# Expert loop of a mixer and MoE block: block stores from ScalarE's queue instead of GpSimd's, and weight loads that wait for earlier ones to arrive

**Profiler page.** The page is one execution under the profiler, slowest core; times in us unless marked ns, Lnnn a source line. Parts: engine busy times, 40 slices in busy tenths (PEclk is TensorE's granted clock), DMA queues, the critical chain, the costliest instruction groups (busy, mean ns, idle before and its releaser), DMA issues.

```text
span 1329.6 us, 35569 instructions
## 1 busy us (share of the span) xinstructions
PE 1134.2 (85%) x15274; PEld 757.9 (57%) x15275; DVE 626.9 (47%) x1540; ACT 230.9 (17%) x463; POOL 218.5 (16%) x294
## 2 busy tenths in 40 slices
PE   5899999989999999899993688888888788788644
PEld 2435455545555555554553677777777677577522
DVE  4647477715666666547968222222222222122138
ACT  1200022223444444211212000000000000000013
POOL 0000100020000001100000233323332233222245
PEclk9998899989999999799985899999999999999868
DMA  8957340040000002403329989999999999999994
GB/s 315 330 194 276 111 167 1 1 158 0 1 0 1 1 1 64 158 22 117 136 79 383 349 317 362 397 401 390 403 402 401 403 402 402 402 403 401 403 354 178
DMA packets 102303, 308.70 MB, mean 232 GB/s; under 512 B 17474, under 2 KB 18914, under 8 KB 102132
## 3 DMA queue, kind: packets, MB, share of 16 engines
q1 hardware_dynamic: 74224, 255.86, 50.1%
q0 software_dynamic: 19040, 35.66, 7.5%
q10 hardware_dynamic: 8996, 16.61, 3.5%
HBM read 279.66 MB, written 28.33 MB: 232 GB/s over the span
## 4 chain that ended last, share of the span: by engine, by line
PE 69%; DVE 14%; DMA 9%; issue 4%; ACT 3%; ACTq 1%; DVEq 0%; POOL 0%; POOLq 0%
PE ps L1622 19%; PE ps L1332 14%; PE ps L1633 10%; PE ps L1564 6%; DMA area<-in_w 4%; PE ps L1465 4%; PE ps L1413 3%; PE ps L1493 2%; DMA ring<-in_w 2%; PE ps L1298 2%; DVE area L1201 1%; DVE ones L1199 1%; PE ps L1447 1%; DVE small L907 1%; DMA ring<-in_ada_w 1%
## 5 line engine op out<-in xcount | busy, mean ns | idle before, releaser
L1332 PE MATMUL ps<-hx,ring 128*128 128x512 f32 x544 | 263.8, 625 | 5.0 <-DVE hx L863 4.2
L1622 PE MATMUL ps<-ring,keep 128*32 128x128 f32 x5248 | 156.5, 278 | 11.7 <-DVE keep L1192 7.6
L1332 PEld LDWEIGHTS ps<-hx,ring 128*128 128x128 f32 x544 | 101.7, 199 | 109.5 <-issue 108.6
L1622 PEld LDWEIGHTS ps<-ring,keep 128*32 128x32 f32 x5248 | 149.4, 112 | 20.5 <-issue 13.7
L1199 DVE TENSOR_TENSOR ones<-mean,ps 128x64 f32<-128x64 f32 x156 | 31.4, 201 | 266.6 <-PE ps L1622 266.6
L1633 PE MATMUL ps<-ring,area 128*32 128x256 f32 x1312 | 81.0, 387 | 37.9 <-DVE area L1201 35.0
L743 ACT ACTIVATE mean<-ps 128x128 f32<-128x128 f32 x78 | 21.7, 278 | 513.2 <-PE ps L1622 513.2
L1633 PE MATMUL ps<-area 128*32 128x256 f32 x1184 | 74.5, 390 | 38.5 <-DVE area L1201 29.8
L1564 PE MATMUL ps<-ring 128*128 128x512 f32 x192 | 86.1, 606 | 1.4 <-DVE area L1104 1.4
L1633 PEld LDWEIGHTS ps<-ring,area 128*32 128x32 f32 x1312 | 46.6, 111 | 63.3 <-issue 49.1
L1413 PEld LDWEIGHTS ps<-area 128*128 128x128 f32 x448 | 59.0, 196 | 40.2 <-DVE area L933 21.3
(11 more groups left out here) (270 smaller groups left out, 1475.3 us busy)
## 6 DMA issues: line engine op xcount, KB each, us to landing
ring<-in_w SPq DMA_DIRECT2D x48, 2048.0 KB, 25.4
area<-in_w SPq DMA_DIRECT2D x32, 2048.0 KB, 25.4
hx<-in_w SPq DMA_DIRECT2D x16, 2048.0 KB, 25.4
ring<-in_ada_w SPq DMA_DIRECT2D x12, 2048.0 KB, 10.1
ring<-in_w_in SPq DMA_DIRECT2D x5, 2048.0 KB, 11.3
y_d<-area POOLq DMA_DIRECT2D x52, 128.0 KB, 7.3
y_d<-area POOLq DMA_DIRECT2D x8, 512.0 KB, 13.3
area<-in_x ACTq DMA_DIRECT2D x8, 512.0 KB, 4.0
```

The lines of the kernel that those rows point to most:

```text
L1332: last = M(bank(z % 2), lhsT=stationary[:, k], rhs=hT[:, k, half * HALF:(half + 1) * HALF], start=(k == 0), stop=(k == KD - 1))
L1622: last = M(o[g * BLK:(g + 1) * BLK, 0:P], lhsT=xT[:, k * BLK:(k + 1) * BLK], rhs=W[:, k, g * P:(g + 1) * P], start=(k == 0), stop=(k == KD ...
```

**Starting point.**

- median of 3 runs: 1331.34 us (1331.32 to 1331.57)
- profiled execution, own time: 1331.32 us
- its span: 1329.6 us
- PE busy: 1134.2 us (85%)
- DVE busy: 626.9 us (47%)
- ACT busy: 230.9 us (17%)
- POOL busy: 218.5 us (16%)
- DMA, whole span: 308.70 MB, mean 232 GB/s
- 1000 to 1250 us: PE busy 205.63 us, DMA share 1.03, 402 GB/s

**Task.**

```python
def _hier_moe(h, w_group, b_group, w_sub, b_sub, w1, w3, w2):
    xt = h.reshape(T, D)
    # group = top 1 of 4, then top 2 of its 8 experts -> eid, weights
    ...
    # tokens are sorted by expert and padded to whole blocks
    xb = x_pad[slot_tok].reshape(n_blocks, EXPERT_BLOCK, D)

    def expert_block(args):
        xblk, e = args
        hid = jax.nn.silu(xblk @ w1[e]) * (xblk @ w3[e])
        return hid @ w2[e]

    yb = lax.map(expert_block, (xb, blk_e)).reshape(P, D)
    out = jnp.zeros((T + 1, D), h.dtype).at[slot_tok].add(yb * slot_w[:, None])[:T]
```

**Modification.** The store of a block is issued by ScalarE, behind the silu of the same block, where GpSimd issued it before. GpSimd's loop now only gathers. All eight clearing stores signal on `y_cleared`, and VectorE gives `y_out` its first count. SyncE waits, before it orders `w1` and `w3` of a set, until `w3` of the set before has arrived, and before it orders `w2`, until `w1` of the same set has arrived.

```diff
-            def load_expert(b, p):
+            def load_expert(b, p, turn):
                 e = sp.value_load(orderi[0:1, bass.ds(p, 1)], min_val=0, max_val=NE - 1)
                 last = sp.value_load(bendi[0:1, bass.ds(p - SETS, 1)], min_val=1, max_val=MAX_BLOCKS)
+                sp.wait_ge(w3_in[b - 1], turn * 16 + (16 if b else 0))
                 sp.wait_ge(up_done, last)
                 load_gate_up(b, bass.ds(e, 1))
+                sp.wait_ge(w1_in[b], turn * 16 + 16)
                 sp.wait_ge(y_done, last)
                 load_down(b, bass.ds(e, 1))
 
             with sp.Fori(1, NE // SETS) as i:
                 for b in range(SETS):
-                    load_expert(b, i * SETS + b)
+                    load_expert(b, i * SETS + b, i)
...
             for n in range(NT):
-                cleared = y_cleared if n < NT - TURN else y_out[n - NT + TURN]
-                pool.dma_start(y_d[(NT + NT + n) * P:(NT + NT + n + 1) * P, :], xin[0]).then_inc(cleared, 16)
+                pool.dma_start(y_d[(NT + NT + n) * P:(NT + NT + n + 1) * P, :], xin[0]).then_inc(y_cleared, 16)
...
-            pool.wait_ge(y_cleared, 16 * (NT - TURN))
-            for s in range(TURN):
-                pool.wait_ge(y_out[s], 16)
...
                     gather(s)
-                    pool.wait_ge(y_scaled, j * TURN + s + 2)
-                    pool.dma_start(y_d[bass.ds(j * (TURN * BLK) + s * BLK, BLK), :].rearrange("r (q c) -> q r c", q=Q4),
-                                   yo[s]).then_inc(y_out[s], 16)
...
             act.dma_start(g1, ln1_g.broadcast_to([P, D])).then_inc(norm_in, 16)
-            act.wait_ge(y_cleared, 16 * (NT - TURN))
-            for s in range(TURN):
-                act.wait_ge(y_out[s], 16)
+            act.wait_ge(y_cleared, 16 * NT)
...
                     act.wait_ge(gate_done, j * TURN + s + 1)
                     nc.scalar.activation(sl, bank(2)[:, 0:P], ACT.Silu).then_inc(silu_out, 1)
+                    act.wait_ge(y_scaled, j * TURN + s + 2)
+                    act.dma_start(y_d[bass.ds(j * (TURN * BLK) + s * BLK, BLK), :].rearrange("r (q c) -> q r c", q=Q4),
+                                  yo[s]).then_inc(y_out[s], 16)
...
             dve.sem_inc(y_scaled, 1)
+            for s in range(TURN):
+                dve.sem_inc(y_out[s], 16)
```

**Predicted.** TensorE often sets the pace until about 1084 us, then the weight stream. About 3 us from the last store, perhaps 0.5 of issue, under 1 for other stores and 0 for waits gave 3 to 4 us less: 1327.5 us (1321 to 1336).

**After the run.** Change in run time: +5.3%.

| | before | after |
|---|---|---|
| median of 3 runs | 1331.34 us | 1402.44 us (1400.69 to 1402.57) |
| ratio, 95% interval | | 1.0529 [1.0508, 1.055] |
| profiled execution, own time | 1331.32 us | 1398.71 us |
| its span | 1329.6 us | 1396.6 us |
| 1000 to 1250 us: PE busy, DMA share, GB/s | 205.63 us, 1.03, 402 | 186.27 us, 0.94, 356 |

The kernel became 5.3% slower, 71 us. The DMA view of the changed kernel from 1030 to 1180 us (the same stretch as the earlier trace rows) has 353 GB/s where 403 were moved, with holes in the row of rates. Columns of the queues: packets, MB, share of 16 engines.

A forecast was written before the change was run, and what follows sets the result against it.

The forecast's parts named there:

- The first step: Last store, on the path to the end: in ScalarE's queue it saves about 3 us, perhaps 0.5 us of issue.
- The second step: Other 77 stores of the expert loop: bytes stay; for roughly 25 in the saturated 180 us, under 1 us difference.
- The third step: SyncE's two waits on arrivals: the next load should be queued before the engines run dry, so 0 us.
- The rival named for "slower": After 1084 us, engines finishing apart idle 0.4 us at some 25 wait openings: 10 us, giving 1338 us; chance slower 0.24.

**Why the prediction was wrong.**

**The outcome.** A time of 1327.5 us (1321 to 1336) was forecast, and 1402.44 was measured. The cause is the access pattern of the moved store, not the engine that issues it and not the new waits. Its outermost dimension has 4 groups, and in ScalarE's queue only as many DMA engines take part as there are groups. Four engines carry 32 packets of 1 KB per block each, where an even spread gives every engine 8.

Four runs show it. With the store moved and SyncE's waits left out the kernel took 1402.8 us. With the waits added and the store left with GpSimd it took 1330.85. With everything as in the change, but the 128 pieces of 1 KB written one behind the other (the even store below), it took 1327.09. That even store without the waits took 1329.07. Stores in 8 and in 2 groups then set the size of the loss:

| outer groups of the store | entries per store in the semaphore's record | 1 KB packets of a block on each engine at work | time, us | over the even store, us | extra packets x 78 blocks x 46 ns |
|---|---|---|---|---|---|
| 128 pieces in order | up to 16 (some are missing) | 8 | 1327.09 | | |
| 8 | 9 | 16 | 1352.12 | 25 | 29 |
| 4, the change | 5 | 32 | 1402.44 | 75 | 86 |
| 2 | 3 | 64 | 1530.06 (one run) | 203 | 201 |

The even store and the change are from different sets of runs, in which the kernel before took 1332.85 and 1331.34 us.

The count of entries is one more than the groups in the three uneven stores. For this the Trainium skill, page "DMA: Bandwidth & Descriptors", section "Why a DMA increments its semaphore by 16 and not by 1", has the rule. A transfer issued by ScalarE or SyncE runs on the largest number of engines up to 16 that divides the slowest dimension of both patterns (of size above 1), and the issuing sequencer writes the missing counts at once. By that rule 4 groups beside 128 partitions mean 4 engines and one more entry, and 8 and 2 groups mean 9 and 3 entries. The traces agree at all three: in the change the first of the five entries comes 1.0 to 1.3 us after the start of the order, and the last 13.5 us after it (median).

The traces do not name the engines, but the weight transfers count those that are late. These are the medians, in us after the first entry, of the complete transfers from 800 us on:

| kernel | 8th entry | 9th | 12th | 13th | 14th | 15th | 16th |
|---|---|---|---|---|---|---|---|
| before | 1.1 | 1.2 | 1.5 | 1.7 | 1.8 | 1.9 | 2.4 |
| waits alone | 0.6 | 1.0 | 1.4 | 1.6 | 1.6 | 1.6 | 1.9 |
| even store, with the waits | 0.3 | 0.3 | 0.4 | 0.5 | 0.5 | 0.6 | 0.9 |
| 8 groups | 0.3 | 2.5 | 3.5 | 3.6 | 3.8 | 4.0 | 4.2 |
| 4 groups, the change | 0.2 | 0.3 | 0.5 | 4.5 | 4.8 | 5.5 | 6.0 |
| 4 groups, without the waits | 0.2 | 0.3 | 0.5 | 15.0 | 16.0 | 16.5 | 16.6 |
| 2 groups | 0.2 | 0.3 | 0.4 | 0.4 | 0.6 | 5.4 | 6.0 |

Eight, four and two engines are late, as many as the store has groups.

**How four engines slow all.** Each 2 MB weight transfer is shared by all 16 and has landed only when the last has its part. From 1030 to 1180 us a load packet took 168 ns (84.6% of 16 x 150 us, divided by 12101 packets). Three transfers give each engine 96 such packets, 16.1 us. The 2.44 blocks of an expert (78 / 32) bring each of the four 78 store packets of 45 ns, 3.5 us, and the gathers' queue has 4.5% of the time, 0.9 us. The sum, an estimate, is 20.5 us per expert for the four. With the even store a load packet took 158 ns (92.0%, 13990 packets): 15.1 us, 0.9 for the 20 store packets of 45 ns on each engine and 0.9 for the gathers, 16.9 us. So 2.6 us of the difference are the store packets and 1.0 is the slower load packet, which no run explains. In the changed kernel SyncE's orders for one expert after the other stood 20.6, 20.0 and 18.6 us apart, and with the even store 16.9, 17.3 and 16.7:

```profile
1142.27 0.92 SPq L365 DMA_DIRECT2D area<-in_w  x2
1155.88 0.37 SPq L368 DMA_DIRECT2D area<-in_w  x1
1162.85 0.93 SPq L365 DMA_DIRECT2D ring<-in_w  x2
1176.14 0.37 SPq L368 DMA_DIRECT2D ring<-in_w  x1
1182.82 0.93 SPq L365 DMA_DIRECT2D ring<-in_w  x2
1195.55 0.37 SPq L368 DMA_DIRECT2D ring<-in_w  x1
1201.37 0.92 SPq L365 DMA_DIRECT2D hx<-in_w  x2
```

Those are the changed kernel's orders (start us, us, line, what). The same in the kernel with the even store:

```profile
1116.23 0.93 SPq L365 DMA_DIRECT2D ring<-in_w  x2
...
1133.09 0.93 SPq L365 DMA_DIRECT2D ring<-in_w  x2
...
1150.35 0.95 SPq L365 DMA_DIRECT2D hx<-in_w  x2
...
1167.00 0.92 SPq L365 DMA_DIRECT2D area<-in_w  x2
```

TensorE's clock was not the cause. Its mean granted clock from 1000 to 1250 us was 0.97 before, 0.88 after the change and 0.97 with the even store. It was still 1.00 from 1080 to 1135 us, where the DMA engines already moved only 354 GB/s. The end of the loop hangs on weight landings.

**The first step, the last store saves 3 us.** It took GpSimd's 7.3 us for 128 KB and ScalarE's 4.0 us for 512 KB of `x` as properties of the two queues. But those `x` loads stand at 551 to 658 us, where the DMA share was 0.26, and the stores beside a full stream of weights. And the `x` load has 128 rows outermost, the store 4 groups. As changed, the last store took 10.20 us to land where GpSimd's took 6.97. Shared out evenly, ScalarE's took 5.82: 1.2 us less rather than 3.

**The second step, the other 77 stores cost under 1 us.** This is the step that failed: they cost most of the 71 us, 57.9 us by the landing of the last weights. It compared the two queues' bytes per engine time, as if the 16 DMA engines were one. It said "their bytes stay", which is true, and never asked how a transfer is dealt to the engines when its order moves from the software queue to a hardware queue. In ScalarE's queue four engines carried each store. With the same pattern in GpSimd's queue each store left 16 entries and no four engines were late with the weights (the first two rows of the table of entries); how GpSimd's queue dealt the data itself, the entries alone don't show. A mean share hides the uneven load: after the change the queue of the stores has 4.7%, and that small share, on four engines, took the loads from 92.3% to 84.6%.

**The third step, the waits cost nothing.** That held by itself: with the two waits alone the kernel took 1330.85 us, ratio 0.9984 [0.9957, 1.0011]. The reason given was that one transfer is still queued when a wait opens; it holds while the engines finish a transfer nearly together. From the first to the last of a transfer's 16 entries it was 1.9 us with the waits alone and 6.0 us in the change, and one transfer takes 5.2 us at 403 GB/s. In the changed kernel the twelve fast engines are through the queued transfer before the wait opens, and idle; the views by stretch show it (us, PE, PEld, DVE, ACT, POOL busy, PEclk, DMA share, GB/s), around the orders of 1135.46 and 1155.88 us:

```profile
1126.00:1135.00 9.00, 7.25 (x204) 5.94 (x200) 2.71 (x11) 0.28 (x1) 1.34 (x3) 1.00 1.00 393
1135.00:1138.00 3.00, 3.00 (x112) 2.88 (x107) 0.42 (x1) 0.28 (x1) 0.98 (x1) 1.00 0.63 206
...
1146.00:1155.00 9.00, 7.94 (x221) 6.74 (x225) 2.61 (x10) 0.28 (x1) 2.28 (x4) 1.00 1.02 404
1155.00:1158.00 3.00, 2.91 (x108) 2.64 (x99) 0.00 (x0) 0.28 (x1) 0.05 (x1) 1.00 0.64 206
```

**The rival named for "slower".** The prediction's strongest way to be slower was just this picture: with the waits, engines that end apart idle each time a wait opens, priced at 10 us. The picture is in the trace, but it is a symptom: with the store moved and the waits left out the kernel took 1402.8 us all the same. The fast engines then run ahead by 15 us and more instead of pausing, and the weights come no earlier, since by the sum above the four slow engines have work all the time in either kernel. To see a mechanism named in advance and take it for the cause would have been the wrong reading here.

**What is not settled.** How much of the 75 us comes through the loads and how much through VectorE's waits for `yo` (42.7 us, in 12 waits) was not taken apart by a run. The last weights landed 57.9 us later, and with 8 groups the loss of 25 us came with no wait of VectorE for a store in the loop, so the loads carry at least a large part. That the four engines are the same in every store is not seen directly either; in 72 of the 76 complete weight transfers just four entries came more than 1.5 us late, which fits. What a store in GpSimd's queue does on the 16 engines was not looked at beyond its 16 entries.

**What to carry to other kernels.**

Before a DMA is moved from GpSimd's queue to that of ScalarE or SyncE, look at the outermost dimension of both its access patterns: with 2, 4 or 8 groups there, no more than 2, 4 or 8 engines carried all of it here, and a transfer that needs all 16 waited for them. The Trainium skill, page "DMA: Bandwidth & Descriptors", section "Rules for kernel authors", says to put a dimension whose size is a multiple of 16 outermost; here that alone was worth 75 us, 1402.44 against 1327.09. In a trace, a queue's share of the DMA time is a mean over 16 engines and can't show this; the number of entries that a transfer leaves on its semaphore can, and so can a gap between the entries of a large load beside it: its place says how many engines are late.

**What the runs showed of the hardware.**

- An engine can stand in its own DMA order. With two groups 30 of ScalarE's 78 store orders took 6.7 to 9.6 us; with four groups the median was 0.55 us and none took more than 1.2. SyncE did so in the kernel before, in 16.43 us for two orders of 2 MB, and not with the waits alone, where the queue is shallow:

```profile
1170.18 16.43 SPq L365 DMA_DIRECT2D ring<-in_w  x2
...
1169.55 0.92 SPq L365 DMA_DIRECT2D area<-in_w  x2
```

- Load and store packets take turns in an engine, about one for one. From 1165 to 1177 us ScalarE's queue moved 237 packets with four groups and 119 with two, which is one in 0.20 us on each engine at work in both. A 4 KB load packet (159 ns, the median) and a 1 KB store packet (46 ns) make 0.205 us. By this estimate a store takes 32 x 0.205 = 6.6 us on its four engines, and 13.1 us on two, the step per block seen there. That is why a share of about 5.5% is already a full queue, and why with four groups a store landed after 13.5 us (median of 78, the longest 20.2), with the stores ahead of it in the same queue. With eight groups the median was 7.9 us. The rows are those of four groups and of two:

```profile
q10 hardware_dynamic: 237, 0.24, 5.5%
...
q10 hardware_dynamic: 119, 0.12, 2.8%
```

- All kernels with the store in ScalarE's queue, the even ones too, end 5 us later after their last arithmetic. SyncE's waits at the end (us in total, times, longest) of the changed kernel:

```profile
SPq L61 <- PEq L61: 5.1, 1, 5.1
```

and of the kernel with the waits alone, which has the store at GpSimd as before:

```profile
SPq L61 <- PEq L61: 0.2, 1, 0.2
```

With the even store this takes back more than half of what its weights and its last store gain: its last store was ordered 8.1 us earlier than before (1260.37 against 1268.46) and landed 1.2 us sooner, and the span is 3.2 us shorter. Why TensorE is later there is open; no run looked at it.
